# Modulation products in four column tiles of the array

**Profiler page.** The page is one execution under the profiler, slowest core; times in us unless marked ns, Lnnn a source line. Parts: engine busy times, 40 slices in busy tenths (PEclk is TensorE's granted clock), DMA queues, the critical chain, the costliest instruction groups (busy, mean ns, idle before and its releaser), DMA issues.

```text
span 2678.1 us, 32291 instructions
## 1 busy us (share of the span) xinstructions
PE 2479.7 (93%) x12361; PEld 1998.7 (75%) x12361; DVE 1986.8 (74%) x2252; ACT 1394.3 (52%) x1534; POOL 20.2 (1%) x29
## 2 busy tenths in 40 slices
PE   7997799986968999999999999998899999989998
PEld 3746678865557888888888888886677887868887
DVE  6887885666676898888888898997766554775554
ACT  2404333432145777777777777775444444454543
POOL 0000000000100000000000000000000000000000
PEclk9998899988978999999999999999899999989999
DMA  9462366742335999999999999995213553503452
GB/s 297 155 186 87 118 251 232 260 143 95 110 126 188 354 374 343 371 350 363 359 359 378 364 369 350 364 358 187 77 51 121 175 186 101 195 1 110 157 187 80
DMA packets 274341, 598.11 MB, mean 223 GB/s; under 512 B 28721, under 2 KB 37247, under 8 KB 273025
## 3 DMA queue, kind: packets, MB, share of 16 engines
q1 hardware_dynamic: 252144, 580.30, 60.8%
q10 hardware_dynamic: 22034, 15.67, 2.1%
HBM read 594.87 MB, written 1.06 MB: 223 GB/s over the span
## 4 chain that ended last, share of the span: by engine, by line
PE 82%; DVE 10%; issue 3%; ACT 2%; DMA 2%; ACTq 0%; DVEq 0%; POOLq 0%
PE PS L224 79%; PE PS L246 4%; DMA MOD<-in_s_b_im 1%; DVE H L180 1%; DVE AR L180 1%; DVE WF L180 1%; DVE MOD L180 1%; ACT WH L216 1%; DVE SMALL L191 1%; DVE HF L180 1%; ACT AR L216 1%; DVE WL L180 0%; DVE WF L209 0%; DVE X L180 0%; DVE H L188 0%
## 5 line engine op out<-in xcount | busy, mean ns | idle before, releaser
L180 DVE TENSOR_TENSOR WL<-RG,WH 128x1024 fp32r<-128x1024 f32 (+1 forms) x558 | 913.3, 1645 | 421.3 <-ACT WH L216 420.3
L216 ACT ACTIVATE WH<-RG 128x1024 fp32r<-128x1024 f32 (+1 forms) x558 | 779.5, 1400 | 664.7 <-PE PS L224 621.1
L224 PE MATMUL PS<-WH,HTR 128*128 128x512 f32 (+2 forms) x2856 | 831.3, 389 | 34.0 <-DVE HTR L180 10.6
L224 PEld LDWEIGHTS PS<-WH,HTR 128*128 128x128 f32 x2856 | 537.3, 190 | 145.0 <-DVE HTR L180 12.0
L224 PE MATMUL PS<-WL,HTR 128*128 128x512 f32 (+2 forms) x1428 | 496.4, 386 | 0.0
L224 PE MATMUL PS<-WH,ATR 128*128 128x512 f32 x1624 | 458.3, 394 | 14.5 <-DVE WL L180 7.2
L224 PEld LDWEIGHTS PS<-WH,ATR 128*128 128x128 f32 x1624 | 306.7, 190 | 79.6 <-DVE WL L180 13.4
L224 PE MATMUL PS<-MW,HTR 128*128 128x512 f32 x1332 | 326.3, 394 | 0.0
L224 PEld LDWEIGHTS PS<-WL,HTR 128*128 128x128 f32 x1428 | 271.1, 190 | 53.2 <-issue 1.2
L224 PEld LDWEIGHTS PS<-MW,HTR 128*128 128x128 f32 x1332 | 246.0, 188 | 49.3
L224 PE MATMUL PS<-WL,ATR 128*128 128x512 f32 x812 | 265.4, 393 | 0.0
(11 more groups left out here) (230 smaller groups left out, 1926.8 us busy)
## 6 DMA issues: line engine op xcount, KB each, us to landing
RG<-in_moe_w_gate SPq DMA_DIRECT2D x112, 1024.0 KB, 6.1
RG<-in_moe_w_up SPq DMA_DIRECT2D x112, 1024.0 KB, 6.3
RG<-in_moe_w_down SPq DMA_DIRECT2D x112, 1024.0 KB, 6.5
RG<-in_w_ff SPq DMA_DIRECT2D x64, 1024.0 KB, 5.1
RG<-in_mod_w SPq DMA_DIRECT2D x48, 1024.0 KB, 5.2
RG<-in_w_in SPq DMA_DIRECT2D x34, 1024.0 KB, 7.6
RG<-in_w_out SPq DMA_DIRECT2D x16, 1024.0 KB, 5.0
RG<-in_ffn_w_gate SPq DMA_DIRECT2D x14, 1024.0 KB, 5.1
```

What stands on the lines that cost most here:

```text
L180: return self.did(lambda: self.e.tensor_tensor(o, a, b, op))
L216: return self.did(lambda: self.e.activation(o, a, f, bias=bias, scale=scale))
L224: return self.did(lambda: self.e.matmul(o, l, r, start=start, stop=stop))
```

**Starting point.**

| what | value |
|---|---|
| time, median of 3 runs | 2681.42 us (2679.08 to 2681.46) |
| profiled execution: own time | 2679.93 us |
| profiled execution: span | 2678.1 us |
| TensorE matmul (PE) busy | 2479.7 us, 93% |
| TensorE weight load (PEld) busy | 1998.7 us, 75% |
| VectorE (DVE) busy | 1986.8 us, 74% |
| ScalarE (ACT) busy | 1394.3 us, 52% |
| DMA mean rate | 223 GB/s |
| chain that ended last, by engine | PE 82%, DVE 10%, issue 3%, ACT 2%, DMA 2% |

**Reference program.**

```python
c_act = jax.nn.silu(c)
for layer in range(DEPTH):                       # DEPTH = 2
    mod = c_act @ mod_w[layer] + mod_b[layer]    # (1 x 1024) @ (1024 x 6144)
    sh_m, sc_m, gt_m, sh_f, sc_f, gt_f = jnp.split(mod[:, None, :], N_MOD, axis=-1)
    h = x * (1 + sc_m) + sh_m
    ...                                          # w_in, S5 and GLA mixers, w_out
    x = _layer_norm(DN_ALPHA * x + (1 + gt_m) * y, ln_mix_g[layer], ln_mix_b[layer])
    h = x * (1 + sc_f) + sh_f
    ...                                          # SwiGLU (layer 0) or mixture of experts (layer 1)
    x = _layer_norm(DN_ALPHA * x + (1 + gt_f) * f, ln_ffn_g[layer], ln_ffn_b[layer])
```

**Patch.** The four row groups of a load no longer add up in the same PSUM rows. Each goes to its own column tile of the array, 128 rows x 32 columns, with its output in partitions 32k to 32k+31 of bank 3; block n of a set is row n of each of the four tiles. So a set leaves four partial rows for each block. ScalarE copies the whole bank to ROW4. For scales and shifts, a product with a constant 0/1 matrix (K_S4, which picks partitions n, 32+n, 64+n, 96+n) replaces the transposes: it adds the partial rows and turns them into columns. The two blocks of a gate now form one set, and for each a product of constant weights (GS, K_S4's column over 128 columns) with ROW4 adds the partial rows and spreads the sum over all partitions, into bank 3, one after the other, each read by VectorE before the next. The orders of the first layer's mixers' stage get four more pieces of modulation on TensorE and two more on ScalarE; the other orders stay.

```diff
+K_S4 = K_HM + 2
+K_N = K_S4 + 4
...
+    for n in range(4):
+        c[n::32, K_S4 + n] = 1.0
...
-    ("mixers0", "a"): "gsmbgggssgbgggmgsggsgggggggssssggg",
+    ("mixers0", "a"): "gsmbggmgssgbgggmgsggsmgggggggssssggg",
...
-    ("mixers0", "pe"): "mgmmsmsgmgmggmmmmsmggsmmsssmssssssmggmggsssssggssggsgmmssggsggsggggg",
+    ("mixers0", "pe"): "mgmmmmsmsmgmmgmmgmmgmsmggsmssssmsmssmssggmggmsssssmggmssggsgssggsggsggggg",
...
-        CBC = ROWT.rearrange("p (k n) -> p k n", k=8)
-        CZ = sb("CZ", 56)[:, :].rearrange("p (k n) -> p k n", k=8)
+        GS = ROWT[:, 0:256]
+        CZ = sb("CZ", 280)[:, :].rearrange("p (k n) -> p k n", k=8)
...
-        MODS = (0, 0, 4), (0, 4, 1), (0, 5, 1), (0, 6, 4), (0, 10, 1), (0, 11, 1), (1, 6, 4)
+        MODS = (0, 0, 4), (0, 4, 2), (0, 6, 4), (0, 10, 2), (1, 6, 4)
+        MODS_READ = 0, 1, 3, 4, 6
...
                     if n == n0 and ld.g == 0:
-                        pe.wait_ge(mod_v, i)
+                        pe.wait_ge(mod_v, MODS_READ[i])
                     pe.wait_ge(W.landed[ld.slot], ld.use)
                     for k in range(4):
-                        c = ld.g + k
-                        if m == 1:
-                            x = pe.mm(PS[:, 3, :], CBC[:, c, :], ld.dst[:, k, :], c == 0, c == 7)
-                        else:
-                            x = pe.mm(PS[0:4, 3, :], CZ[:, c, 3 - n + n0:7 - n + n0], ld.dst[:, k, :],
-                                      n == n0 and c == 0, n == n0 + 3 and c == 7)
+                        x = pe.mm(PS[32 * k:32 * k + 32, 3, :], CZ[:, ld.g + k, 3 - n + n0:35 - n + n0], ld.dst[:, k, :],
+                                  n == n0 and ld.g == 0, n == n0 + m - 1 and ld.g == 4)
                     x.then_inc(W.raw_used)
             if m == 4:
                 yield
                 pe.wait_ge(mod_a, 0, f"rows{i}")
                 for j in range(4):
-                    x = pe.tr(PS[:, 3, 4 * j:4 * j + 4], ROW4[0:4, j * 128:j * 128 + 128], KC[0:4, K_ID:K_ID + 4])
+                    x = pe.mm(PS[:, 3, 4 * j:4 * j + 4], ROW4[:, j * 128:j * 128 + 128], KC[:, K_S4:K_S4 + 4], True, True)
                 x.then_inc(mod_pe, f"columns{i}")
+            else:
+                for n in range(2):
+                    yield
+                    pe.wait_ge(mod_a, 0, f"rows{i}")
+                    pe.wait_ge(mod_v, MODS_READ[i] + n)
+                    pe.mm(PS[:, 3, :], GS[:, n * 128:n * 128 + 128], ROW4[:, :], True, True).then_inc(mod_pe, f"gate{i}{n}")
 
         def a_mod(a, i):
             l, n0, m = MODS[i]
             a.wait_ge(*W.of["mod", l, n0 + m - 1][1].raw)
-            a.act(ROW4[0:4, :], PS[0:4, 3, :], ACT.Copy).then_inc(mod_a, f"rows{i}")
+            a.act(ROW4[:, :], PS[:, 3, :], ACT.Copy).then_inc(mod_a, f"rows{i}")
...
+        def v_mod_gate(v, i, n):
+            dst = (GTM if MODS[i][1] < 6 else GTF)[:, n * 512:n * 512 + 512]
+            v.wait_ge(mod_pe, 0, f"gate{i}{n}")
+            v.wait_ge(gate_in, 2)
+            v.stt(dst, PS[:, 3, :], 1.0, dst, ADD, ADD).then_inc(mod_v)
...
             v.ms(CZ, 0.0)
             v.last.cp(CZ[:, :, 3], sm(24, 8)).then_inc(silu_v, "c")
             v.wait_ge(consts_in, 1)
-            for k in range(8):
-                v.ts(CBC[:, k, :], KC[:, K_ONE:K_ONE + 128], sm(24 + k, 1), None, MUL)
+            for n in range(2):
+                v.ts(GS[:, n * 128:n * 128 + 128], KC[:, K_ONE:K_ONE + 128], KC[:, K_S4 + n:K_S4 + n + 1], None, MUL)
```

More of the change, by code:

```diff
@@ L44 @@
 K_HM = K_QM + 4
-K_N = K_HM + 2
+K_S4 = K_HM + 2
+K_N = K_S4 + 4
 def t5_buckets(rel):
@@ L396 @@
     ("second1", "a"): "xkxkkxxdxkxxkxkxkkxxxxxxxxkxxccxxxxxdxdbdcxxxxccxdcxdxdccbbdcbbdbbcdbbcdbdbcbcddcdbc",
-    ("mixers0", "a"): "gsmbgggssgbgggmgsggsgggggggssssggg",
+    ("mixers0", "a"): "gsmbggmgssgbgggmgsggsmgggggggssssggg",
     ("mixers0", "g"): "gggggggggggggg",
-    ("mixers0", "pe"): "mgmmsmsgmgmggmmmmsmggsmmsssmssssssmggmggsssssggssggsgmmssggsggsggggg",
+    ("mixers0", "pe"): "mgmmmmsmsmgmmgmmgmmgmsmggsmssssmsssmssggmggmsssssmggmssggsgssggsggsggggg",
     ("mixers0", "v"): "bsgmgggmsgsgsssbggmggsggbgggggggmgsbgbgmggsggggggggmgsggggssggsgggggg",
@@ L1507, in pe_mods @@
                 pe.wait_ge(sums_v, 0, "row3")
-                yield from pe_mod(pe, 6)
+                yield from pe_mod(pe, 4)
             else:
-                for i in range(1, 6):
+                for i in range(1, 4):
                     yield from pe_mod(pe, i)
@@ L1515, in v_mods, with a_mods @@
                 yield from v_row_sums(v)
-            for i in ((6,) if l else range(1, 6)):
+            for i in ((4,) if l else range(1, 4)):
+                if MODS[i][2] == 2:
+                    for n in range(2):
+                        yield
+                        v_mod_gate(v, i, n)
+                else:
+                    yield
+                    v_mod(v, i)
+                    v_ln_cols(v, l, 8 * l, 16 + 8 * l, 4)
+        def a_mods(a, l):
+            for i in ((4,) if l else range(1, 4)):
                 yield
-                v_mod(v, i)
-                if i in (3, 6):
-                    v_ln_cols(v, l, 8 * l, 16 + 8 * l, 4)
+                a_mod(a, i)
         def nothing(*_):
@@ L1536, in a_mixers @@
         def a_mixers(a, l):
-            weave(a, f"mixers{l}", s=a_s5(a, l), g=a_gla(a, l), m=once(lambda: a_mod(a, 6 if l else 3)),
+            weave(a, f"mixers{l}", s=a_s5(a, l), g=a_gla(a, l), m=a_mods(a, l),
                   b=once(lambda: (a_second_in(a), a_ln_rows(a, 1, "mix", 1))) if l else once(lambda: a_s5_in(a, 1)))
```

**Outcome.** Change in run time: +1.1%.

The changed kernel takes 2708.86 us (2708.76 to 2709.62, 4 runs) against 2680.25 us for the kernel before in the same comparison: the ratio is 1.0106, 95% interval 1.0093 to 1.0119. It is slower by 28.6 us; 15 us less had been predicted.

The account below looks back on a forecast made before the run. Prediction took DMA loads to bound the part before the mixers, VectorE the first layer's mixers, and TensorE with waits the second's; 1 + 5 + 10 - 1 = 15 us less gives 2666 us, range 2650 to 2679.

Parts of the forecast that it names:

- A load in column tiles taken as 1.0 to 1.5 us instead of 3.47: Modulation products: a 1 MB load in four column tiles takes 1.0 to 1.5 us, saving near 2.2 us a load.
- Before the mixers TensorE would only wait for loads, worth 1 us: Before the mixers, eight loads: DMA engines are full at 3.1 us a load, so only 1 us is saved.
- In the first layer's mixers VectorE bounds the stretch, so 5 us of 26 remain: First layer's mixers: 26 us could go by TensorE alone, but VectorE is busy 67.80 of 77 us; 5 us saved.
- In the second layer's mixers 10 us of 18 remain: Second layer's mixers: eight loads give 18 us by TensorE; waits between engines and loads eat part, leaving 10 us saved.
- Gate products and turns on one bank, 1 us net: Added work: four gate products (3.5 us), a ScalarE copy and TensorE-VectorE turns on one bank cost about 1 us net.
- The strongest other way, that column tiles don't overlap: Column tiles reading the same 128 rows: loads stay at 3.47 us plus added work, about 2692 us; slower given 0.09.

**Why the prediction was wrong.**

The main cause: TensorE's modulation products had filled its waits for VectorE. Made 3.8 times shorter, they left it idle in those waits, the granted clock fell to 0.5 (1.2 GHz), and the other products of the two mixers' stages ran at half speed for long stretches. Products of zero weights in just two waits of the second layer's stage took that stage from 97.2 to 77.0 us; filling the waits of both stages took the whole from 2708.9 us to 2678.9 us, 0.9987 times the kernel before (0.9977 to 0.9996), with nothing of the change undone. The step of the prediction that failed is the worth of TensorE's freed time: it counted that time as saved or, at worst, as hidden behind VectorE, and had no term for a clock that falls in the new waits.

- **A load in column tiles taken as 1.0 to 1.5 us instead of 3.47.** Right in kind and on the careful side at full clock: 32 records, four loads, take 3.64 us where they took 13.90, which is 0.91 us a load and 3.8 times faster. At half clock a load takes 1.93 us, and before the mixers it took 1.94. The Trainium skill, "TensorE: Matmul & The Clock Gate", in Part 3 under "Measured speedup vs the span model", has 2.38 times for three column tiles; 3.8 for four agrees with it in kind.
- **Before the mixers TensorE would only wait for loads, worth 1 us.** That it waits is right: 0.9 to 1.1 us ahead of each of four loads there, with the DMA engines at 346 GB/s. The 1 us isn't shown. The mixers begin 1.0 us earlier than in the kernel before, but they do so, too, in a run of the kernel before with products left out of the mixers' stages alone (113.70 us against 114.83), so it lies within what executions differ by.
- **In the first layer's mixers VectorE bounds the stretch, so 5 us of 26 remain.** VectorE's busy time was seen rightly (98.5 us in the stage before, 98.6 after), but this step failed: it took TensorE's freed time to be worth nothing at worst. The stage grew by 15.7 us, from 127.8 to 143.6. Its clock fell from 0.93 to 0.68. The 256 short S5 products took 13.93 us instead of 7.37, and the last 25 us of work ran at 0.50 after a wait of 6.23 us for VectorE. Filling four waits there brought 12.0 us back.
- **In the second layer's mixers 10 us of 18 remain.** The same step failed, with the order of work unchanged around it. Eight loads lost 16.2 us of TensorE's time, but waits grew by 7.9 us (18.3 against 10.3 us of the stage) and the other products by 20.8 us: -16.2 + 7.9 + 20.8 = 12.5 us more. With TensorE's time per load put back, either by adding all row groups up in one column tile or by products of zero weights, the stage took 84.8 and 84.9 us, as before (84.6).
- **Gate products and turns on one bank, 1 us net.** In the first layer's stage this was too low, but its size can't be read alone. With column tiles for the sets of four blocks only, and gates and orders as before, that stage took 124.9 us in its profiled execution, which was over 9 us faster than the other three; with the gate pairs and their order it takes 143.6 us. Part of the difference is again the clock, since the gates' long loads had covered a VectorE step of 6.04 us. With the waits filled, the stage is still 3.8 us over the kernel before. As much, 3.6 us, stands already where the new order has two loads ahead of GLA products that VectorE waits for: VectorE's S5 chain starts 34.4 us into the stage there, and 30.8 us in the kernel before. With loads of full length it starts 46.8 us into the stage, and the stage is 34 us longer; what made up the other 18 us stays open.
- **The strongest other way, that column tiles don't overlap.** That didn't happen. The loss came by a way that wasn't named: leaving out three of four products per load in the kernel before, with no tiles and no hand-offs, cost 24 us by itself (2707.9 against 2684.0 us, ratio 1.009).

A warning stood in the profile before. From 143 to 220 us TensorE was busy 76.38 of 77.00 us at a clock of 1.00 while VectorE was busy 67.80 us beside it, so of the 26 us that 12 shorter loads were to take off TensorE there, about 17 had to become waits. And the clock stood at 0.50 already at the end of the first layer's stage, behind waits of 1.79 and 1.06 us for VectorE (window, its length, busy us of PE, PEld, DVE, ACT and POOL, then clock, DMA share and GB/s):

```profile
226.00:232.00 6.00, 4.93 (x21) 4.19 (x19) 4.46 (x5) 0.00 (x0) 0.00 (x0) 0.50 0.02 3
```

The Trainium skill, "TensorE: Matmul & The Clock Gate", Part 1, section "What's actually happening", has 1.2 GHz as the default state that activity releases. The trace agrees: in the changed kernel the clock is 0.50 after a wait of 5.47 us, and the 14 records behind that wait take 3.32 us where they took 1.80.

**What to carry to other kernels.**

Before work is taken off TensorE, ask what engine it waits for next: where it would then wait for VectorE, the work may be what keeps the clock up, and less of it can make everything else on TensorE slower. If it is shortened all the same, fill the waits that it leaves with products that nobody reads (nine of them were worth 20 us here), or move other work there. And an order tuned for long pieces has to be looked at again when they get short, and the other way round.

**What the runs showed of the hardware that was not expected.**

Four products in four column tiles, each reading another row group of one load, with 32-bit data, take 0.91 us at full clock where the four took 3.47 us one after the other, about the time of one.

The clock did not fall after waits alone. In the changed kernel it fell again in the middle of the second layer's stage, although TensorE had been busy 2.00 of 2.00 us in each window from 714 us on (columns as in the window above; the clock is the third number from the end):

```profile
722.00:724.00 2.00, 2.00 (x16) 1.75 (x15) 2.00 (x6) 0.60 (x1) 0.00 (x0) 1.00 0.00 0
724.00:726.00 2.00, 2.00 (x17) 1.01 (x15) 1.05 (x3) 0.67 (x2) 0.00 (x0) 0.87 0.00 0
726.00:728.00 2.00, 2.00 (x11) 0.94 (x4) 1.74 (x3) 0.54 (x2) 1.64 (x2) 0.50 0.00 0
```

With the wait ahead of it (694 to 700 us) filled with products of zero weights, the clock was 1.00 throughout the same products, so the column tiles alone don't bring it down; what it came from is open. In the stage before the mixers a load in column tiles took 1.94 us at a recorded clock of 1.00, about the length that it has at 0.50 elsewhere (1.93 us); whether the record or something else is behind this was not tried.
